# Output norm of a gated linear-attention layer: products interleaved with the spread, and weight low parts moved between VectorE and GpSimd

## What was changed

TensorE no longer sets all 16 spreads ahead of the products. It sets four, and then, for each tile k, the spread of tile k + 4 and the three products of tile k for unit 0; the remaining units follow as before, three of them outside the loop. GpSimd makes the low parts of weight units 0 and 1 (before: of unit 0, and of six of the 16 tiles), VectorE the low parts of all 16 tiles (before: of ten) and of unit 2 (before: of units 1 and 2). ScalarE makes the high part of unit 1 behind tile 2 instead of behind tile 11.

```diff
@@ multiply_unit @@
-                        if name == "gdn_out":
-                            pe_gated_tile(pe, k)
-                        else:
-                            pe.wait_ge(x_lo, SPLITS[name][0] + k + 1)
+                        pe.wait_ge(x_lo, SPLITS[name][0] + k + 1)
@@ act_gate_norm @@
                 act.copy(o_hi[:, j, :], z[:, j, :]).then_inc(x_hi, 1)
-                if j == 11:
+                if j == 2:
                     high_part(act, "gdn_out", 0, 1, VH, free=True)
@@ pe_gate_norm @@
-            for j in range(VH):
+            def spread(j):
                 rows = slice(32 * (j % 4), 32 * (j % 4) + 32)
-                if j >= 4:
-                    pe.wait_ge(S6["dve"].sem, S6["dve"].count(f"out{j - 4}"))
                 pe.matmul(psum[:, SPREAD_BANKS[j % 4], 0:T], ...)
+            for j in range(4):
+                spread(j)
+            w = UNITS["gdn_out"][0]
+            tile = single_tile(VH)
+            for k in range(VH):
+                if k + 4 < VH:
+                    pe.wait_ge(S6["dve"].sem, S6["dve"].count(f"out{k}"))
+                    spread(k + 4)
+                if k == 0:
+                    pe.wait_ge(lo_done, w + 1)
+                    pe.wait_ge(lane_free[1], free_count("gdn_out", 0, 0, 1))
+                pe.wait_ge(x_lo, SPLITS["gdn_out"][0] + k + 1)
+                last = three_products(pe, bank("gdn_out", 0, 1)[:, 0:T], tile(hi_ring[w % RING], k, 1), tile(ring_lo[w % RING], k, 1),
+                                      o_hi[:, k, :], o_lo[:, k, :], k == 0, k == VH - 1)
+            last.then_inc(unit_done, 1)
@@ pool_gate_norm @@
             low_part(pool, "gdn_out", 0, VH)
-            for j in POOL_TILES:
-                pool.wait_ge(x_hi, SPLITS["gdn_out"][0] + j + 1)
-                pool.tensor_tensor(o_lo[:, j, :], z[:, j, :], o_hi[:, j, :], ALU.subtract).then_inc(S6["pool"].sem, S6["pool"].step(f"low{j}"))
+            low_part(pool, "gdn_out", 1, VH)
@@ dve_gate_norm @@
             def tile_low(j):
-                if j not in POOL_TILES:
-                    dve.wait_ge(x_hi, SPLITS["gdn_out"][0] + j + 1)
-                    dve.tensor_tensor(o_lo[:, j, :], z[:, j, :], o_hi[:, j, :], ALU.subtract).then_inc(x_lo, 1)
+                dve.wait_ge(x_hi, SPLITS["gdn_out"][0] + j + 1)
+                dve.tensor_tensor(o_lo[:, j, :], z[:, j, :], o_hi[:, j, :], ALU.subtract).then_inc(x_lo, 1)
...
-            dve.wait_ge(S6["pool"].sem, S6["pool"].count(f"low{POOL_TILES[-1]}"))
-            dve.memset(xpg[1][:, 0:GP], 0.0).then_inc(x_lo, len(POOL_TILES))
-            dve.wait_ge(lo_done, UNITS["gdn_out"][0] + 1)
-            low_part(dve, "gdn_out", 1, VH)
+            dve.memset(xpg[1][:, 0:GP], 0.0)
+            dve.wait_ge(lo_done, UNITS["gdn_out"][0] + 2)
             low_part(dve, "gdn_out", 2, VH)
@@ pe_add @@
-            with pe.Fori(0, n // 4) as i:
+            for u in range(from_unit, 4 * (from_unit > 0)):
+                multiply_unit(pe, name, 0, u, single_tile(kn), high, low, kn, lanes=(1,))
+            with pe.Fori(int(from_unit > 0), n // 4) as i:
```

More of the change, by code:

```diff
@@ L1860, in build @@
         SPREAD_BANKS = (4, 5, 6, 7)
-        POOL_PAIRS, SUM_ORDER, POOL_TILES = (0, 1), (2, 3, 0, 4, 5, 1, 6, 7), (5, 7, 9, 11, 13, 15)
+        POOL_PAIRS, SUM_ORDER = (0, 1), (2, 3, 0, 4, 5, 1, 6, 7)
         ACT_PAIRS = [g for g in SUM_ORDER if g not in POOL_PAIRS]
@@ L1866, in build @@
                   dve=steps("gate_norm_dve", ["pick0", "pick1", "gated0", "gated1", "gated2", "inv"] + [f"out{j}" for j in range(8)] + ["gated3"] + [f"out{j}" for j in range(8, VH)]),
-                  pool=steps("gate_norm_pool", [f"sq{g}" for g in POOL_PAIRS] + [f"low{j}" for j in POOL_TILES]))
+                  pool=steps("gate_norm_pool", [f"sq{g}" for g in POOL_PAIRS]))
         o_hi = rounded("gated_high", o_heads)
@@ L1961, in dve_gate_norm, with pe_add @@
             norm_f0.dve_inverse(dve)
-        def pe_add(pe, name, high, low, kn, from_tile=None):
+        def pe_add(pe, name, high, low, kn, from_tile=None, from_unit=0):
             w0, n = UNITS[name]
             pe.wait_ge(x_lo, split_count(name) if from_tile is None else SPLITS[name][0] + from_tile)
-            with pe.Fori(0, n // 4) as i:
+            for u in range(from_unit, 4 * (from_unit > 0)):
+                multiply_unit(pe, name, 0, u, single_tile(kn), high, low, kn, lanes=(1,))
+            with pe.Fori(int(from_unit > 0), n // 4) as i:
                 for j in range(4):
@@ L3262, in _ @@
             pe_gate_norm(pe)
-            pe_add(pe, "gdn_out", lambda k: o_hi[:, k, :], lambda k: o_lo[:, k, :], VH, from_tile=0)
+            pe_add(pe, "gdn_out", lambda k: o_hi[:, k, :], lambda k: o_lo[:, k, :], VH, from_unit=1)
             pe.sem_inc(stage_closed, 1)
```

## The computation

```python
def gdn_mixer(...):
    ...
    o, s_new = chunk_gated_delta(q, k, v, g, beta, s0)
    o = rms_norm(o, out_norm_w) * jax.nn.silu(z.reshape(b, t, GDN_V_HEADS, GDN_DV))
    return o.reshape(b, t, GDN_V_DIM) @ w_out, s_new, new_buf
```

## Baseline

| | us |
|---|---|
| median of 3 runs | 1522.45 |
| lowest, highest run | 1520.68, 1523.34 |
| the profiled execution | 1520.06 |
| its span in the trace | 1518.1 |
| TensorE busy (share of the span) | 1448.0 (95%) |
| VectorE busy | 920.8 (61%) |
| ScalarE busy | 795.8 (52%) |
| GpSimd busy | 336.8 (22%) |

### Its profile

The page is one execution under the profiler, slowest core; times in us unless marked ns, Lnnn a source line. Parts: engine busy times, 40 slices in busy tenths (PEclk is TensorE's granted clock), DMA queues, the critical chain, the costliest instruction groups (busy, mean ns, idle before and its releaser), DMA issues. The chain is left out here.

```text
span 1518.1 us, 37276 instructions
## 1 busy us (share of the span) xinstructions
PE 1448.0 (95%) x13627; PEld 1264.0 (83%) x13627; DVE 920.8 (61%) x1797; ACT 795.8 (52%) x1607; POOL 336.8 (22%) x519
## 2 busy tenths in 40 slices
PE   8999999999999999799999999998999979999998
PEld 7999976677767766489999999996677769999997
DVE  5898554555465455664777753435677776777731
ACT  6767645666557556543544442324666654544531
POOL 2343044243454433410000000105233200000000
PEclk9999999999999999889999999998999999999999
DMA  7765363434543533535555666737566535555651
GB/s 204 243 193 169 96 126 64 101 76 104 104 121 71 109 71 84 131 98 139 151 154 138 173 155 121 231 125 241 177 189 204 167 115 149 139 153 151 176 135 35
DMA packets 288066, 211.98 MB, mean 140 GB/s; under 512 B 29813, under 2 KB 279701, under 8 KB 287586
## 3 DMA queue, kind: packets, MB, share of 16 engines
q1 hardware_dynamic: 278748, 179.05, 44.8%
q0 software_dynamic: 8880, 30.48, 7.1%
q10 hardware_dynamic: 340, 1.12, 0.2%
HBM read 187.76 MB, written 22.85 MB: 139 GB/s over the span
## 5 line engine op out<-in xcount | busy, mean ns | idle before, releaser
L689 PE MATMUL psum<-h_rounded,weights_low 128*128 128x320 f32 x1248 | 394.2, 316 | 2.2 <-DVE weights_low L665 2.2
L691 PE MATMUL psum<-h_rounded,weights_high 128*128 128x320 f32 x1248 | 387.9, 311 | 0.0
L690 PE MATMUL psum<-weighted_x_low,weights_high 128*128 128x320 f32 x864 | 267.4, 310 | 0.0
L689 PEld LDWEIGHTS psum<-h_rounded,weights_low 128*128 128x128 f32 x1248 | 235.4, 189 | 8.8 <-DVE weights_low L665 2.9
L691 PEld LDWEIGHTS psum<-h_rounded,weights_high 128*128 128x128 f32 x1248 | 235.6, 189 | 0.0
L665 DVE TENSOR_TENSOR weights_low<-sbuf_resident,weights_high 128x2048 fp32r<-128x2048 f32 x88 | 201.0, 2287 | 28.9 <-ACT weights_high L650 28.8
L650 ACT CAST weights_high<-sbuf_resident 128x2048 fp32r<-128x2048 f32 x89 | 168.1, 1892 | 95.1 <-PE psum L691 60.9
L1374 ACT COPY sbuf_resident<-psum 64x256 f32<-64x256 f32 x256 | 108.3, 423 | 129.7 <-PE psum L1311 127.4
L690 PEld LDWEIGHTS psum<-weighted_x_low,weights_high 128*128 128x128 f32 x864 | 166.0, 192 | 0.2
L757 POOL COPY sbuf_stages<-sbuf_stages 128x2 f32<-128x2 f32 (+1 forms) x76 | 35.5, 467 | 448.6 <-DVE sbuf_stages L2103 383.5
L749 ACT ACTIVATE sbuf_stages<-sbuf_stages,sbuf_resident 128x336 f32<-128x336 f32 (+1 forms) x76 | 44.1, 581 | 166.0 <-DVE sbuf_stages L2103 163.5
(11 more groups left out here) (499 smaller groups left out, 2964.8 us busy)
## 6 DMA issues: line engine op xcount, KB each, us to landing
sbuf_resident<-in_ffn_w_up_dram SPq DMA_DIRECT2D x88, 512.0 KB, 4.8
sbuf_resident<-in_gdn_w_in_dram SPq DMA_DIRECT2D x48, 512.0 KB, 4.9
sbuf_resident<-in_ffn_w_down_dram SPq DMA_DIRECT2D x32, 704.0 KB, 6.5
sbuf_resident<-in_cache_nsa_kv_dram SPq DMA_DIRECT2D x256, 64.0 KB
sbuf_stages<-in_state_gdn_s_dram POOLq DMA_DIRECT2D x16, 512.0 KB, 8.2
out_gdn_s_sample_dram<-sbuf_stages SPq DMA_DIRECT2D x16, 512.0 KB, 4.0
sbuf_resident<-in_gdn_w_out_dram SPq DMA_DIRECT2D x16, 512.0 KB, 5.6
sbuf_stages<-in_cache_nsa_kv_dram POOLq DMA_DIRECT2D x64, 128.0 KB, 3.1
```

Source lines behind the costliest of these rows:

```text
L689: pe.matmul(out, w_lo, x_hi_tile, start=first, stop=False)
L690: pe.matmul(out, w_hi, x_lo_tile, start=False, stop=False)
L691: return pe.matmul(out, w_hi, x_hi_tile, start=False, stop=last)
```

## A guess before measuring

The stage was taken to be worth unit 0's end, paced by VectorE: 660.4 instead of 662.63, 2.2 us earlier, so 1522.45 - 2.2 = 1520.3 us. The range was 1516.6 to 1523.4 us.

## Measured

Change in run time: +0.99%.

The kernel became slower: 1536.23 us, the median of five runs (1532.26 to 1541.59), against 1522.33 us before. The ratio is 1.0099, with a 95% interval of 1.0077 to 1.0122; the median rose by 13.9 us.

What follows compares the result with a forecast made beforehand.

Steps and rivals of the forecast that it cites:

- What bounds the stage: TensorE has no gap from the first products to stage end, so the stage gains what unit 0's end gains, 2.2 us.
- The second hold of VectorE by GpSimd: GpSimd's second weight subtraction holds tile 1's low part on VectorE as the first did (3.84 us), until about 647.7.
- VectorE sets their pace: Unit 0's products: VectorE's 26 tile operations after 647.7, ten in 4.00 us, take 10.4 us, plus one gate product of 1.54.
- The price of a spread: In unit 0's slower case, three products and a spread at some 0.27 us each: 1.07 us a tile, sixteen tiles.
- The slower outcome: TensorE stays at 0.50 clock until unit 0 ends, about 664; about 1525 us; over 0.2% slower had chance 0.11.

## Afterwards

### Why the prediction was wrong

The prediction was 1520.3 us, a gain of 2.2 us; measured were 1536.23 against 1522.33. The main cause is the spread, the small matmul that brings one head's factor to 128 partitions: it uses 32 rows of TensorE's array, and the change sets one between the three products of a tile and those of the next, which use 128 rows. For ten tiles a period, from one tile's first product to the next tile's, took 2.46 us, where 0.8 us had been forecast, and TensorE's granted clock stayed at 0.50, half of full speed. With nothing changed in the new kernel but the interleaved spreads contracted over all 128 rows, it took 1520.49 us, against 1521.23 for the old kernel in the same runs.

- **What bounds the stage: right.** The prediction said that the stage is worth what the end of the first weight unit is worth. From the norm's reciprocal to the second unit's first product it became 14.1 us longer, and the whole stretch to the last product 14.3 us.
- **The second hold of VectorE by GpSimd: right, and in size.** GpSimd's second weight subtraction was expected to hold a tile's low part on VectorE for its whole length, and so to bring the second tile's low part 12.7 us after the start of the reciprocal (647.7 less 635.0). That tile's products began 12.75 us after it (652.58 less 639.83).
- **"VectorE sets their pace": wrong.** This is the step that failed: VectorE was to set the pace of unit 0's products. It was given ten operations in 4.00 us, 0.8 us for a tile, and TensorE's own time for a spread and three products was not set beside it. In the run VectorE waited for TensorE's spreads, 13.6 us in all. From the second tile to the twelfth ten periods took 24.6 us; by VectorE's pace, with its gate product of 1.54 (one operation that multiplies four tiles by their gates), they would have taken 9.5.
- **The price of a spread: mis-sized.** The slower outcome that the prediction named had the right mechanism: TensorE stays at 0.50 of its clock to the end of the unit. But it took a spread for one matmul of 0.27 us, so that a tile came to 1.07 us (and for all sixteen tiles, where twelve have one) and the time to 1525. A spread is two float32 instructions in the trace. At the half clock three products take 0.80 us; with a spread in the 128-row form a tile took 1.87, with one in the 32-row form 2.46. So a spread costs a tile 1.07 us by itself, and 0.59 more in the other form.
- **Two parts of the loss.** Going from the 32-row to the 128-row form took a tile from 2.46 to 1.87 us at the same half clock, and then the clock rose and made it 0.98. For ten tiles that is, as an estimate, 5.9 us by the form and 8.9 by the clock. The split depends on the order: in the 32-row form a tile took 1.36 us at the full clock, and so counted the clock is worth 11.0 and the form 3.8. In the run the same ten tiles took 12.3 us (650.12 to 662.37) in place of 24.6, as the clock rose only in the third of them. The low clock is no remnant of the waits ahead: with extra matmuls that had brought TensorE to 1.00 first, the pattern with 32-row spreads ran at 1.36 us a tile for four tiles and then at 2.46, at a clock of 0.50, with no gap in TensorE's work.
- **The rival cause, the new sharing of low parts, is small.** With TensorE's old order and the new sharing the kernel took 1525.70 us, a ratio of 1.0025 (1.0007 to 1.0044). With the interleaving alone and the old sharing it took 1536.58, as slow as the whole change.

The old trace showed the price of a spread in one place, where its last spread stood ahead of the first product. The load of the weights of each begins with it:

```profile
652.24 0.49 PEld L1907 LDWEIGHTS psum<-sbuf_stages,sbuf_resident 32*128 32x128 f32 x2 [0.30 <-DVE sbuf_stages L1948]
...
653.60 0.29 PEld L689 LDWEIGHTS psum<-gated_high,weights_low 128*128 128x128 f32 x1 [0.86 <-issue]
```

The product came 1.36 us behind the spread, with no wait for another engine in its bracket, just as in the new kernel. The row of the first four spreads, on four different groups of rows, suggests less, as they finished in 1.45 us together.

The Trainium skill, page "TensorEngine Tiling (Array Packing)", section "Key Properties", says that a change of tiling mode, not just of tile, drains TensorE. The trace agrees in that a spread of another form between products cost 0.59 us a tile more than one of the same form, at the same clock; the drain itself is not seen in it.

The idea of the change did hold in another form. With the spreads set four together between the products, everything else as in the new kernel, VectorE did set the pace: it worked without a wait from 647.01 to 658.98, and unit 1's first product came 25.3 us after the reciprocal (634.35 to 659.65), against 27.4 in the old kernel. The stretch to the last product was 2.1 us shorter than in the old kernel, near the 2.2 us that had been forecast; the kernel's time (1519.86 us, a ratio of 0.9992, 0.9975 to 1.0009) can't be told from the old one's.

What stays open: why the clock fell in the one pattern and rose in the others. It rose with 128-row spreads, and with 32-row spreads set four together; no run separated the number of changes of form from the number of rows that the spreads use.

### What to carry to other kernels

Before small matmuls are moved in between large ones, price one alone, in its own form and type, between two large ones; the time of several in a row is no measure, since neighbours on different rows overlap (at the half clock four finished in 1.45 us, and one alone kept the next product away for 1.36). If they have to be mixed, set several of the small form together, or write them in the form of the large ones, even though that multiplies by many zeros: either took the kernel from 1536 us back to some 1520. And count every engine of the loop for each tile, TensorE too, at the clock that it will have there.

### What the runs showed of the hardware

- In the kernel with extra matmuls ahead of the pattern, TensorE's clock went from 1.00 to 0.50 while its records had no gap: busy 4.00 of 4.00 us both in the stretch from 664 (at 1.00) and in that from 670 (at 0.50), in a pattern of one 32-row float32 spread and three 128-row products. A full busy column did not go with a full clock.
- One 32-row spread between products kept the next product away for 1.36 us at the half clock and for 0.73 at the full one (664.27 to 665.00, in the kernel with extra matmuls); four of them together did so for 1.46, while the clock rose from 0.50 to 1.00.
- A float32 matmul of 128 x 128 by 320 cost three to four times a product of the rounded parts. At the full clock nine of the extra ones kept the next product away for 4.71 us (657.42 to 662.13), 0.52 each, where a product takes 0.15; at the half clock a spread in that form added 1.07 us to a tile, where a product takes 0.27.
- Two weight subtractions in a row on GpSimd (7.83 us) held two operations of VectorE with both inputs in SBUF for 3.82 and 3.70 us, where they otherwise take 0.48. A multiplication of VectorE that reads PSUM came through during the second subtraction in its usual 0.47 us.
